# Expert weights fetched a stage earlier, the shift added at the split of gathered rows, and the routing lists built in two parts

## The chip, the cores and the metric

The kernel runs on one core of a Trainium2 chip. The metric is the device time of one execution in microseconds (us), the median over executions. TensorE is written PE, VectorE DVE, ScalarE ACT, GpSimd POOL and SyncE SP, as in the profile.

## The reference, cut to what matters

All data is float32: 512 tokens, width 1024. The first block ends in an output projection `w_o` whose result is added to the residual `x_mid`; that is normalised and modulated, and goes through a mixture of experts. Each token chooses one of 4 groups and two of its 8 experts, so there are 1024 assignments over 32 experts; an expert has three weight matrices of 2 MB each.

```
    x_mid = x + g1 * y
    h2 = modulate(rmsnorm(x_mid, norm_ffn[l]), sh2, sc2)      # h * (1 + scale) + shift
    ...
    def run_block(args):                  # 128 rows of one expert
        tok, e, wt = args
        xb = h[tok]
        y = (jax.nn.silu(xb @ w_g[e]) * (xb @ w_u[e])) @ w_d[e]
        return y.astype(jnp.float32) * wt[:, None]
```

A second block (a mixer and an MLP) follows; the change does not touch it.

## The kernel before, in words

Three stages follow each other: `mixer_stage`, `moe_stage`, `second_stage`. Every matrix product is made in three passes: an operand is split into a rounded part (`hi`, a copy by ACT) and the rest (`lo`, a subtraction by DVE), and PE adds hi*lo, lo*hi and hi*hi (L1535 to L1537 for gate and up, L1546 to L1548 for down). So each weight has to be loaded, split by ACT, split by DVE, and then used.

**Units and blocks.** The experts' weights come in units of 1 MB (a tile of 128x2048); six units make one block: two of gate, two of up, two of down. There are six raw buffers (`RAW = 6`) and four split buffers (`SPLIT = 4`). ACT may split a unit when it has landed and PE has used the unit that held the split buffer (`unit_used`); SP may load into a raw buffer when DVE is done with it (`lo_done`). PE works through the blocks in a loop with two blocks a turn; in it, it does gate of the next block, turns this block's activations and the next gathered rows (transposes), does up of the next block and down of this one. Block b below 32 is the first 128 rows of expert b; an expert with more than 128 rows has further blocks, numbered 32 and up. The number of turns, `last`, is loaded from memory by each engine ahead of its loop.

**The end of the mixer.** The last units of `w_o` give the eight feature tiles of `x_mid`. For each, DVE adds it (L777), ACT scales and squares it, and PE multiplies the scaled tile with the router's weights (`router(c)`, L900). After the last tile come `router(5)` and `router(6)`, the sums of squares (L1003) and `router(7)`. POOL reloads `x_mid` from memory for the residual (L360) when DVE is done with the merged branches (`mlo_done`), and DVE's first L777 waits for that.

**The start of the experts' stage.** PE turns the rows of x back to token order (L1516), ACT copies them out (L1263), DVE multiplies by the row's norm and adds the shift (`token_rows`, L1382), and SP stores the four tiles of 128 tokens to memory (`h2`, L1159). Meanwhile DVE works out who chose which expert, PE sums that up (L1522, L1523), and DVE makes each assignment's rank within its expert, its block and its slot; two one-hot tables multiplied on PE (L1526) give the lists of tokens and of rows per block (`tok_i`, `row_i`). POOL then gathers the rows of a block by an indirect transfer (L1208); PE turns them (L1555), ACT and DVE split them (`x_high` L1279, `x_low` L1458 and L1460), and the first gate product starts. All in-order queues: what stands behind a waiting instruction of an engine waits as well.

## Time and profile before

| | |
|---|---|
| median of 3 executions | 1725.38 us (1722.64 to 1728.64) |
| profiled execution | 1726.99 us, its span 1724.9 us |
| PE busy | 1585.3 us, 92% |
| DVE busy | 1181.1 us, 68% |
| ACT busy | 835.0 us, 48% |
| POOL busy | 185.5 us, 11% |

All times of instructions are counted from the start of the span. The experts' stage begins near 480 us and its last products end near 1080 us. A row of the time line gives start, duration, engine, line, operation, the tile written and the tiles read, how many instructions are merged in the row, and in brackets how long the engine stood idle before it and what released it. Durations overlap a little: successive matmuls of 0.39 us start 0.23 us apart.

### The profile page before, as it was taken

What the parts mean: (1) busy time and instruction counts of PE and PEld (TensorE: products, weight loads), DVE (VectorE), ACT (ScalarE), POOL (GpSimd) and SP (SyncE); (2) the same over time, 40 slices, a digit from 0 to 9 for tenths busy, and PEclk for the clock granted to TensorE, in tenths of its full rate; (3) what the DMA queues carried; (4) which work ended last, traced back from release to release, by engine and by line L of the source; (5) the groups of instructions that cost most, each with busy time, mean ns of one, the idle gap of its engine ahead of it and who ended that gap; (6) DMA issues with size and microseconds to landing.
All of it is one profiled execution on the core that took longest, in us unless ns stands there. A gap on an engine that the chain in (4) does not pass through costs nothing. (4 is left out here: it accounts for less than half of the span.)

```text
span 1724.9 us, 21049 instructions
## 1 busy us (share of the span) xinstructions
PE 1585.3 (92%) x7666; PEld 1303.0 (76%) x7666; DVE 1181.1 (68%) x1406; ACT 835.0 (48%) x912; POOL 185.5 (11%) x173
## 2 busy tenths in 40 slices
PE   7999899979939999999999999397999799999995
PEld 5789677767838888888888888276866588888883
DVE  7787866636368989898888988276666833434346
ACT  2412243362237788888888787242333523222222
POOL 0000000000021232323323231000000000000000
PEclk8999999989969999999999999698999899999998
DMA  8242344423178999999999997533102132323201
GB/s 320 89 155 87 103 147 156 166 74 101 46 285 284 367 369 366 372 378 371 378 367 368 366 369 281 198 110 120 50 27 71 52 100 93 99 96 97 98 25 49
DMA packets 121576, 329.88 MB, mean 191 GB/s; under 512 B 12601, under 2 KB 80313, under 8 KB 96817
## 3 DMA queue, kind: packets, MB, share of 16 engines
q1 hardware_dynamic: 110450, 312.11, 50.0%
q0 software_dynamic: 11072, 17.03, 2.9%
q8 instruction: 36, 0.59, 0.1%
q14 instruction: 18, 0.15, 0.0%
HBM read 333.00 MB, written 20.99 MB: 205 GB/s over the span
## 5 line engine op out<-in xcount | busy, mean ns | idle before, releaser
L1453 DVE TENSOR_TENSOR moe_expert_lo<-moe_expert_raw,moe_expert_hi 128x2048 fp32r<-128x2048 f32 x124 | 281.2, 2289 | 57.5 <-ACT moe_expert_hi L1275 57.5
L1275 ACT ACTIVATE moe_expert_hi<-moe_expert_raw 128x2048 fp32r<-128x2048 f32 x124 | 234.8, 1920 | 25.4 <-PE moe_bank L1548 24.0
L1535 PE MATMUL moe_bank<-moe_expert_lo,moe_x_hi 128*128 128x512 f32 x512 | 202.6, 396 | 0.0
L1536 PE MATMUL moe_bank<-moe_expert_hi,moe_x_lo 128*128 128x512 f32 x512 | 199.7, 390 | 0.0
L1537 PE MATMUL moe_bank<-moe_expert_hi,moe_x_hi 128*128 128x512 f32 x512 | 199.7, 390 | 0.0
L1865 ACT ACTIVATE second_c_hi<-second_c_raw 128x2048 fp32r<-128x2048 f32 x44 | 84.0, 1909 | 162.5 <-PE second_bank L2320 161.2
L2318 PE MATMUL second_bank<-second_cx_lo,second_c_hi 128*128 128x512 f32 x352 | 141.0, 400 | 15.4 <-DVE second_cx_lo L2015 10.2
L827 PE MATMUL mixer_bank<-mixer_h_lo,mixer_w_hi 128*128 128x512 f32 x320 | 132.2, 413 | 10.7 <-DVE mixer_h_lo L577 10.7
L2319 PE MATMUL second_bank<-second_cx_hi,second_c_lo 128*128 128x512 f32 x352 | 138.5, 393 | 0.0
L2320 PE MATMUL second_bank<-second_cx_hi,second_c_hi 128*128 128x512 f32 x352 | 138.3, 393 | 0.0
L2318 PE MATMUL second_bank<-g_lo,second_c_hi 128*128 128x512 f32 x320 | 127.4, 398 | 1.2 <-DVE g_lo L2153 1.2
L1993 DVE TENSOR_TENSOR second_c_lo<-second_c_raw,second_c_hi 128x2048 fp32r<-128x2048 f32 x44 | 100.8, 2290 | 39.1 <-ACT second_c_hi L1865 39.1
L828 PE MATMUL mixer_bank<-mixer_h_hi,mixer_w_lo 128*128 128x512 f32 x320 | 126.7, 396 | 0.0
L829 PE MATMUL mixer_bank<-mixer_h_hi,mixer_w_hi 128*128 128x512 f32 x320 | 126.7, 396 | 0.0
L2320 PE MATMUL second_bank<-g_hi,second_c_hi 128*128 128x512 f32 x320 | 124.7, 390 | 0.0
L2319 PE MATMUL second_bank<-g_hi,second_c_lo 128*128 128x512 f32 x320 | 124.7, 390 | 0.0
L1537 PEld LDWEIGHTS moe_bank<-moe_expert_hi,moe_x_hi 128*128 128x128 f32 x512 | 96.4, 188 | 20.2
L1536 PEld LDWEIGHTS moe_bank<-moe_expert_hi,moe_x_lo 128*128 128x128 f32 x512 | 96.5, 189 | 19.0
L1535 PEld LDWEIGHTS moe_bank<-moe_expert_lo,moe_x_hi 128*128 128x128 f32 x512 | 96.5, 188 | 18.9
L1546 PE MATMUL moe_bank<-moe_expert_lo,moe_a_hi 128*128 128x512 f32 x256 | 99.7, 389 | 2.1 <-DVE moe_a_lo L1475 2.1
L1548 PE MATMUL moe_bank<-moe_expert_hi,moe_a_hi 128*128 128x512 f32 x256 | 99.6, 389 | 0.0
L1547 PE MATMUL moe_bank<-moe_expert_hi,moe_a_lo 128*128 128x512 f32 x256 | 99.6, 389 | 0.0
(405 smaller groups left out, 3186.2 us busy)
## 6 DMA issues: line engine op xcount, KB each, us to landing
moe_expert_raw<-in_w_exp_up_dram SPq DMA_DIRECT2D x64, 1024.0 KB, 7.6
moe_expert_raw<-in_w_exp_down_dram SPq DMA_DIRECT2D x62, 1024.0 KB, 7.3
second_c_raw<-in_w_mlp_dram SPq DMA_DIRECT2D x32, 1024.0 KB, 5.3
moe_shared<-in_w_exp_gate_dram SPq DMA_DIRECT2D x31, 1024.0 KB, 7.1
work<-in_w_exp_gate_dram SPq DMA_DIRECT2D x31, 1024.0 KB, 7.1
mixer_raw<-in_w_in_dram SPq DMA_DIRECT2D x18, 1024.0 KB, 5.1
mixer_raw<-in_w_mod_t_dram SPq DMA_DIRECT2D x16, 1024.0 KB, 4.9
second_c_raw<-in_w_in_dram SPq DMA_DIRECT2D x8, 1024.0 KB, 8.7
```

The costliest lines, as they stand in the source:

```text
L827: pe.matmul(out, a_hi, b_lo, start=first, stop=False)
L828: pe.matmul(out, a_lo, b_hi, start=False, stop=False)
L829: return pe.matmul(out, a_hi, b_hi, start=False, stop=last)
L1275: act_e.activation(w_hi[q][:], raw[r], ACT.Copy).then_inc(hi_done, 1)
L1453: dve.tensor_tensor(w_lo[q][:], raw[r], w_hi[q][:].bitcast(F32), ALU.subtract)\
L1535: pe.matmul(out, x_hi[s][:, c, :], lo[:, k, :], start=(h == 0 and k == 0), stop=False)
L1536: pe.matmul(out, x_lo[s][:, c, :], hi[:, k, :], start=False, stop=False)
L1537: ins = pe.matmul(out, x_hi[s][:, c, :], hi[:, k, :], start=False, stop=(h == 1 and k == 3))
L1993: dve.tensor_tensor(w_lo[slot % SPC][:], raw[slot % RAWC][:], w_hi[slot % SPC][:].bitcast(F32), ALU.subtract).then_inc(lo_done, 1)
L2318: pe.matmul(out, a_hi, b_lo, start=first, stop=False)
L2319: pe.matmul(out, a_lo, b_hi, start=False, stop=False)
L2320: return pe.matmul(out, a_hi, b_hi, start=False, stop=last)
```

## The change

1. **First expert's weights.** The four units of expert 0's gate and up are issued by SP in the mixer stage, behind the last load of `w_o` and a wait for `mlo_done`. They land in `vals` and `kq`, two tiles of the mixer that now outlive it; these also serve as raw buffers 0 to 3 from then on.
2. **Routers.** `router(5)` and `router(6)` are issued inside the last tile's products rather than behind them.
3. **Shift.** Rows are stored as x times the row's norm, by ACT while it copies them out; DVE's `token_rows` is gone. The shift is added to the gathered rows when they are split: as they lie with features on partitions, it is one column per chunk of 128 features, so `x_high` and `x_low` are eight instructions of 128 columns each in place of two of 512.
4. **Short lists first.** The lists for blocks 0 to 31 need only the rank within the expert (a rank of 128 or more matches no slot), so they are built at once. What concerns blocks 32 and up is cut into nine parts and put, with the tokens' gates as a tenth, between the splits of the first six blocks; DVE and PE have these three turns written out, the loop starts at turn 3. Blocks 0 to 27 take their expert number as a constant, so SP does not wait for it.
5. POOL gathers the first three blocks straight by `tok_i`, and makes its tables in another order; the 76 semaphores it clears come after the third gather. ACT and DVE split in another order at the start, and PE multiplies gate of block 0 before it turns the rows of block 1.

```diff
@@ mixer, SP
+            sp.wait_ge(mlo_done, KC)
+            for n, src in enumerate((w["w_exp_gate"], w["w_exp_gate"], w["w_exp_up"], w["w_exp_up"])):
+                sp.dma_start((vals if n < 2 else kq)[:, 2048 * (n % 2):2048 * (n % 2) + 2048], ...)
@@ mixer, PE
+                            if s == NS - 1 and k == 1 and c in (3, 6):
+                                router(KC - 3 if c == 3 else KC - 2)
@@ experts, SP
             for t in range(TC):
-                sp.wait_ge(h2_ready, t + 1)
+                sp.wait_ge(xst_evac, 2 * t + 2)
                 sp.dma_start(dram["h2"][t * 128:(t + 1) * 128, :], h2_rows[:, t, :]).then_inc(h2_stored, 16)
@@ experts, ACT
-                act_e.activation(x_hi[s][:, 0:4, :], bank[0][:], ACT.Copy)
-                act_e.activation(x_hi[s][:, 4:8, :], bank[1][:], ACT.Copy).then_inc(xhi_done, 1)
+                for c in range(KC):
+                    act_e.activation(x_hi[s][:, c, :], bank[c // 4][:, 128 * (c % 4):128 * (c % 4) + 128], ACT.Identity,
+                                     bias=shift[:, c:c + 1]).then_inc(xhi_done, 1)
@@ experts, DVE
+                for c in range(KC):
+                    dve.wait_ge(xhi_done, KC * b + 4 * (c // 4) + 4)
+                    ins = dve.scalar_tensor_tensor(out=x_lo[s][:, c, :],
+                                                   in0=bank[c // 4][:, 128 * (c % 4):128 * (c % 4) + 128],
+                                                   scalar=shift[:, c:c + 1], in1=x_hi[s][:, c, :].bitcast(F32),
+                                                   op0=ALU.add, op1=ALU.subtract)
+            turns(0, (late_blocks, late_firsts, late_slots, late_values))
+            turns(1, (late_ones, late_ones_too, late_experts, late_numbers))
+            turns(2, (late_lists, token_gates))
@@ experts, PE
+            turns(0)
+            turns(1)
+            turns(2, late_list)
```

Three places of the program follow, first as it was and then as it is. On DVE, between the reduction that gives the ranks and the first table of slots, before:

```order
L1394 TENSOR_REDUCE moe_rank<-moe_ranks 128x8 [waits moe_moe_dve_step]
L1396 TENSOR_SCALAR moe_more<-moe_upto 128x32
L1398 SCALAR_TENSOR_TENSOR moe_more<-moe_upto,moe_more 128x32 [waits moe_moe_dve_step] x2
L1400 SCALAR_TENSOR_TENSOR moe_more_end<-ones,moe_more 128x32 [waits moe_moe_dve_step]
...
L1414 TENSOR_TENSOR moe_blk_one<-moe_iota_row,moe_blk 128x384 [waits moe_moe_dve_step]
L1417 TENSOR_TENSOR moe_blk_val<-moe_blk_one,moe_tok_code 128x8x48 [waits moe_moe_dve_step]
L1417 TENSOR_TENSOR moe_blk_val<-moe_blk_one,moe_row_code 128x8x48
L1419 TENSOR_TENSOR moe_slot_one<-moe_iota_row,moe_slot 128x1024
L1382 SCALAR_TENSOR_TENSOR work<-work,r_std,moe_shift 128x1024
L1423 TENSOR_SCALAR moe_tok_i<-moe_bank 128x48 [waits moe_list_ready]
```

And now (`kq` holds the ranks for a while, L1505 is the first split of a weight):

```order
L1412 TENSOR_REDUCE moe_rank<-kq 128x8 [waits moe_moe_dve_step]
L1415 TENSOR_TENSOR moe_slot_one<-moe_iota_row,moe_rank 128x512 [waits moe_moe_dve_step]
L1415 TENSOR_TENSOR moe_slot_one<-moe_iota_row,moe_rank 128x512
L1420 TENSOR_TENSOR moe_gexp<-logits,moe_gmax 128x16
L1421 TENSOR_TENSOR moe_e2<-moe_emax 128x4
L1424 TENSOR_SCALAR moe_tok_i<-moe_bank3 128x32 [waits moe_list_ready]
L1425 TENSOR_SCALAR moe_row_i<-moe_bank3 128x32
L1505 TENSOR_TENSOR moe_expert_lo0<-vals,moe_expert_hi0 128x2048 [waits moe_expert_hi_done]
```

The block planning between L1396 and L1417 has left this place, and so has the multiplication of whole rows (L1382). On PE, where the rows of blocks 0 and 1 are turned and the first gate product starts, before:

```order
L1555 MATMUL moe_bank<-ident,work 128x128 [waits moe_gathered0,moe_xst_evac]
L1555 MATMUL moe_bank<-ident,work 128x128 x7
L1555 MATMUL moe_bank<-ident,work 128x128 [waits moe_gathered1,moe_xlo_done]
L1555 MATMUL moe_bank<-ident,work 128x128 x7
L1535 MATMUL moe_bank<-moe_expert_lo,moe_x_hi 128x512 [waits moe_expert_lo_done]
```

And now:

```order
L1609 MATMUL moe_bank<-ident,work 128x128 [waits moe_gathered0,moe_xst_evac]
L1609 MATMUL moe_bank<-ident,work 128x128 x7
L1589 MATMUL moe_bank<-moe_expert_lo,moe_x_hi 128x512 [waits moe_expert_lo_done,moe_xlo_done]
...
L1609 MATMUL moe_bank<-ident,work 128x128 [waits moe_gathered1]
L1609 MATMUL moe_bank<-ident,work 128x128 x7
```

The gate product no longer stands behind the second gather; the turning of block 1 stands behind the 24 gate products. On SP, at the end of the mixer and the start of the experts' stage, now:

```order
L324 DMA mixer_raw1<-in_w_o_dram 128x8x256 [waits mixer_lo_done]
L327 DMA vals<-in_w_exp_gate_dram 128x2048 [waits mixer_mlo_done]
L327 DMA vals<-in_w_exp_gate_dram 128x2048
L327 DMA kq<-in_w_exp_up_dram 128x2048 x2
...
L1155 DMA moe_shift<-shift_dram 128x8
L1165 DMA h2_rows_dram<-work 128x1024 [waits moe_xst_evac] x4
L1160 DMA work<-in_w_exp_gate_dram 128x2048
L1160 DMA moe_shared<-in_w_exp_gate_dram 128x2048
```

Before, the four units and a fifth stood between the load of the shift and the stores of the rows; now nothing but the shift is ahead of these stores in the stage.

## Rows read from the trace of the kernel before

**Rows 1.** Busy time and instructions of each engine, granted clock and transfers, three stretches

```profile
core 0: us, PE busy (x) PEld busy (x) DVE busy (x) ACT busy (x) POOL busy (x), PEclk, DMA share, GB/s
479.00:519.00 40.00, 11.36 (x57) 10.44 (x58) 27.91 (x72) 14.79 (x19) 11.01 (x17) 0.59 0.82 312
519.00:560.00 41.00, 41.00 (x191) 34.39 (x190) 34.26 (x23) 31.92 (x27) 6.62 (x6) 0.97 0.82 289
560.00:700.00 140.00, 140.00 (x667) 117.77 (x666) 125.11 (x80) 112.96 (x96) 43.62 (x32) 1.00 0.99 368
```

**Rows 2.** Time line of PE, from the mixer's end to the first gate product

```profile
473.43 1.87 PE L900 MATMUL mixer_bank<-mixer_table,work 128*128 128x36 f32 x16
475.13 1.98 PE L1003 MATMUL mixer_bank<-ones,mixer_table 128*128 128x1 f32 x16
476.97 1.90 PE L900 MATMUL mixer_bank<-mixer_table,work 128*128 128x36 f32 x8
479.94 5.51 PE L1516 MATMUL moe_bank<-ident,work 128*128 128x128 f32 x32 [1.07 <-PEq L50]
486.68 0.39 PE L1522 MATMUL moe_bank<-moe_chosen,moe_ones_r 128*128 128x256 f32 x1 [1.23 <-ACT moe_below_r L1268]
496.24 1.95 PE L1526 MATMUL moe_bank<-moe_blk_val,moe_slot_one 128*128 128x96 f32 x8 [9.05 <-DVE moe_slot_one L1419]
511.70 1.95 PE L1555 MATMUL moe_bank<-ident,work 128*128 128x128 f32 x8 [13.52 <-DMA work<-h_rows_dram,moe_tok_col]
517.55 1.94 PE L1555 MATMUL moe_bank<-ident,work 128*128 128x128 f32 x8 [3.90 <-DMA work<-h_rows_dram,moe_tok_col]
519.15 0.78 PE L1535 MATMUL moe_bank<-moe_expert_lo,moe_x_hi 128*128 128x512 f32 x1
```

**Rows 3.** Time line of DVE, 487 to 517 us

```profile
487.53 0.68 DVE L1390 TENSOR_TENSOR_SCAN moe_upto<-moe_not_first,moe_bank 128x256 f32<-128x256 f32 x1
489.16 0.61 DVE L1394 TENSOR_REDUCE moe_rank<-moe_ranks 128x8 f32<-128x256 f32 x1
...
494.96 1.22 DVE L1419 TENSOR_TENSOR moe_slot_one<-moe_iota_row,moe_slot 128x1024 fp32r<-128x1024 f32 x1
...
498.34 2.47 DVE L1382 SCALAR_TENSOR_TENSOR work<-work,r_std,moe_shift 128x1024 f32<-128x1024 f32 x2
...
515.41 0.68 DVE L1460 TENSOR_TENSOR moe_x_lo<-moe_bank,moe_x_hi 128x512 fp32r<-128x512 f32 x1
```

**Rows 4.** Time line of ACT, 483 to 504 us

```profile
483.62 2.62 ACT L1263 ACTIVATE work<-moe_bank 128x512 f32<-128x512 f32 x5 [0.26 <-PE moe_bank L1516]
...
496.40 7.31 ACT L1285 ACTIVATE moe_expert_hi<-moe_expert_raw 128x2048 fp32r<-128x2048 f32 x4 [9.78 <-PEq L1529]
```

**Rows 5.** Time line of POOL, the first two gathers

```profile
505.27 1.93 POOL L1208 DMA_INDIRECT work<-h_rows_dram,moe_tok_col  x1 [5.62 <-DMA h_rows_dram<-work]
...
508.74 2.80 POOL L1208 DMA_INDIRECT work<-h_rows_dram,moe_tok_col  x1 [0.28 <-POOL moe_tok_col L1217]
```

**Rows 6.** Time line of PE in the steady loop, one block apart

```profile
713.56 0.63 PE L1562 MATMUL moe_bank<-ident,work 128*128 128x128 f32 x4
...
731.26 0.63 PE L1562 MATMUL moe_bank<-ident,work 128*128 128x128 f32 x4
```

**Rows 7.** Time line of DVE in the same block, the unit behind x_low

```profile
718.04 2.29 DVE L1453 TENSOR_TENSOR moe_expert_lo<-moe_expert_raw,moe_expert_hi 128x2048 fp32r<-128x2048 f32 x1 [0.51 <-ACT moe_expert_hi L1275]
```

**Rows 8.** Time lines of ACT and DVE: operations of 128 columns, behind one another

```profile
486.10 0.33 ACT L1267 ACTIVATE moe_ones_r<-ones 128x128 fp32r<-128x128 f32 x1
486.30 0.33 ACT L1268 ACTIVATE moe_below_r<-moe_below 128x128 fp32r<-128x128 f32 x1
...
1202.06 0.48 DVE L2117 TENSOR_TENSOR work<-work,second_causal 128x128 f32<-128x128 f32 x2
```

**Rows 9.** Time line of the mixer, the reload of the residual and its users

```profile
435.34 0.75 DVE L777 SCALAR_TENSOR_TENSOR x_mid<-mixer_bank,mod_col,x_mid 128x512 f32<-128x512 f32 x1 [6.71 <-DMA x_mid<-in_x_t_dram]
...
438.11 0.70 ACT L493 ACTIVATE work<-x_mid,s 128x512 f32<-128x512 f32 x1
...
441.53 0.97 PE L900 MATMUL mixer_bank<-mixer_table,work 128*128 128x36 f32 x8
```

More of the change, by code:

```diff
@@ L1242, in _ @@
                                             bounds_check=last_row, oob_is_err=False).then_inc(scattered[s], 16)
+            with pool.Fori(0, 3) as i:
+                turns(i)
+            pool.wait_ge(experts_done, 1)
+            last = pool.value_load(last_i[0:1, 0:1], min_val=15, max_val=NB_MAX // 2 - 1)
+            with pool.Fori(3, last) as i:
+                turns(i)
             for s in range(2):
@@ L1325, in _ @@
                     split_hi(i, s + 1, 3)
+            with act_e.Fori(0, 3) as i:
+                turns(i)
+            act_e.wait_ge(experts_done, 1)
+            last = act_e.value_load(last_i[0:1, 0:1], min_val=15, max_val=NB_MAX // 2 - 1)
+            with act_e.Fori(3, last) as i:
+                turns(i)
             split_hi(last, 0, 4)
@@ L1394, in _ @@
-            dve.tensor_reduce(rank[:], ranks[:].rearrange("p e g -> p g e"), AX.X, ALU.add)
-            counts = upto[:, :, 7:8].rearrange("p e o -> p (e o)")
-            step(dve.tensor_scalar(more[:], counts, 128.0, None, ALU.is_gt))
-            for j in range(2, TC):
-                step(dve.scalar_tensor_tensor(out=more[:], in0=counts, scalar=128.0 * j, in1=more[:],
-                                              op0=ALU.is_gt, op1=ALU.add))
-            step(dve.tensor_tensor_scan(more_end[:], ones[:, 0:32], more[:], 0.0, ALU.mult, ALU.add))
@@ new lines, in _, with slots @@
+            step(dve.tensor_reduce(rank[:], ranks.rearrange("p e g -> p g e"), AX.X, ALU.add))
+            def slots(out, no):
+                return dve.tensor_tensor(out, iota_row[:].unsqueeze(1).to_broadcast([P, no.shape[1], 128]),
+                                         no.unsqueeze(2).to_broadcast([P, no.shape[1], 128]), ALU.is_equal)
+            slots(slot_one[:, 0:4, :], rank[:, 0:4]).then_inc(ones_ready, 1)
+            slots(slot_one[:, 4:8, :], rank[:, 4:8]).then_inc(ones_ready, 1)
@@ L1437, in _, with late_blocks @@
                               emax[:, :, 0:1].rearrange("p t o -> p (t o)"), ALU.subtract).then_inc(gd_ready, 1)
-            dve.wait_ge(experts_done, 1)
-            last = dve.value_load(last_i[0:1, 0:1], min_val=1, max_val=NB_MAX // 2 - 1)
+            dve.wait_ge(list_ready, 1)
+            dve.tensor_scalar(tok_i[:, 0:32], bank[3][:, 0:32], 1024.0, None, ALU.add).then_inc(first_rows_ready, 1)
+            dve.tensor_scalar(row_i[:, 0:32], bank[3][:, 32:64], 2048.0, None, ALU.add)
+            def late_blocks():
+                counts = upto[:, :, 7:8].rearrange("p e o -> p (e o)")
+                step(dve.tensor_scalar(more[:], counts, 128.0, None, ALU.is_gt))
+                for j in range(2, TC):
+                    step(dve.scalar_tensor_tensor(out=more[:], in0=counts, scalar=128.0 * j, in1=more[:],
+                                                  op0=ALU.is_gt, op1=ALU.add))
+                step(dve.tensor_tensor_scan(more_end[:], ones[:, 0:32], more[:], 0.0, ALU.mult, ALU.add))
+                step(dve.tensor_tensor(first[:], more_end[:], more[:], ALU.subtract))
@@ L1489, in _, with turns @@
             split_lo(0, 0, 3)
-            with dve.Fori(0, last) as i:
+            def turns(i, once=()):
                 for s in range(2):
@@ L1495, in _ @@
                     x_low(s, b + 2)
+                    for part in once[2 * s:2 * s + 1]:
+                        part()
                     split_lo(i, s, 5)
@@ L1500, in _ @@
                     split_lo(i, s + 1, 2)
+                    for part in once[2 * s + 1:2 * s + 2]:
+                        part()
                     split_lo(i, s + 1, 3)
+            turns(0, (late_blocks, late_firsts, late_slots, late_values))
+            turns(1, (late_ones, late_ones_too, late_experts, late_numbers))
+            turns(2, (late_lists, token_gates))
+            dve.wait_ge(experts_done, 1)
+            last = dve.value_load(last_i[0:1, 0:1], min_val=15, max_val=NB_MAX // 2 - 1)
+            with dve.Fori(3, last) as i:
+                turns(i)
             split_lo(last, 0, 4)
@@ L1574, in _, with late_list, turns @@
                 gate_like(bank[4][:], 0, 2 + h, h).then_inc(unit_used, 1)
-            pe.wait_ge(experts_done, 1)
-            last = pe.value_load(last_i[0:1, 0:1], min_val=1, max_val=NB_MAX // 2 - 1)
-            with pe.Fori(0, last) as i:
+            def late_list():
+                pe.wait_ge(late_ready, 1)
+                for g in range(8):
+                    ins = pe.matmul(bank[6][:, 0:32], slot_late[:, g, :], late_val[:, g].rearrange("p j n -> p (j n)"),
+                                    start=(g == 0), stop=(g == 7))
+                ins.then_inc(late_listed, 1)
+            def turns(i, once=None):
                 for s in range(2):
@@ L1596, in _ @@
                         down_like(s, q, h).then_inc(unit_used, 1)
+            turns(0)
+            turns(1)
+            turns(2, late_list)
+            pe.wait_ge(experts_done, 1)
+            last = pe.value_load(last_i[0:1, 0:1], min_val=15, max_val=NB_MAX // 2 - 1)
+            with pe.Fori(3, last) as i:
+                turns(i)
             pe.wait_ge(xlo_done, 2 * last + 2)
```

273 lines of the change are left out of this document (139 added, 134 removed).

## The prediction

> **What bounds the kernel now.** I read the busy times by stretch first. In the experts' loop PE is busy for all of 140 us at a granted clock of 1.00 (2.4 GHz), while DVE has 125.11 and ACT 112.96 us of work; from 519 to 560 PE is already busy for 41.00 of 41 us. From 479 to 519, though, PE has 11.36 us of work in 40 at a granted clock of 0.59 [rows 1]. So from its first gate product at 519.15 the stage is a line of PE work without a gap, and a microsecond saved ahead of it is saved at the end, as long as DVE and ACT keep up.
>
> Then PE's time line ahead of that product: it waits 9.05 us for DVE's slot table, 13.52 us for the first gathered rows, 3.90 us for the second [rows 2]. DVE's time line shows what the 9 us are: the ranks are done at 489.77, the slot table starts at 494.96 (block planning, 5.2 us) and takes 1.22 us [rows 3]. POOL's shows the 13.5: the lists are there at about 498.4 (DVE's next row starts at 498.34), but the gather starts at 505.27, after the wait for the stored rows, which in turn wait for DVE's last two `token_rows`, done at 500.81 [rows 3, 5]. The gather takes 6.43 us from its start to PE's start at 511.70, and the second, started at 508.74, 8.8 us [rows 2, 5].
>
> In the loop a block takes 731.26 - 713.56 = 17.70 us [rows 6]. DVE's share of that is 125.11/140 of it, 15.82 us, and ACT's 14.28 us [rows 1]; so DVE has 1.88 us a block to spare and ACT 3.42. The tightest hand-over is the unit behind `x_low`: DVE is done with it at 720.33 [rows 7]. PE starts on it 36 products ahead of 731.26, and successive products start 0.23 us apart: 731.26 - 8.28 = 722.98. That is a lead of 2.7 us.
>
> **The change part by part.** I count on the clock of the profiled execution (1726.99 us, span 1724.9), which is 1.6 us above the median of 1725.38.
>
> *The mixer's end.* Two routers (1.87 us at most) move ahead of the last tile's end, and what they hid, the chain from the tile to its squares, shows now; in exchange half of the sums (1.98/2) fill part of it [rows 2]. Worst +0.9. Best -0.9, if the last router, now nearer to the dense products, runs in the 0.97 us it has elsewhere and not in 1.90 [rows 2, 9], with nothing lost. I take +0.3. The stage then starts at 479.94 as before, and the 0.3 is added at the end.
>
> *Lists.* PE's transposes end at 485.45 (479.94 + 5.51). The two count products started at 486.68 because they waited for ACT's table, and the scan at 487.53 [rows 2, 3]; ACT now makes that table first, so they start at 485.5 and the scan at 486.1. Scan to ranks is 2.24 us as before (487.53 to 489.77): 488.35. The first half of the slot table, half of 1.22, is done at 489.0. From PE's start on the lists (496.24) to the tokens' row (just ahead of 498.34) it was 2.2 us [rows 2, 3]: 491.2 now.
>
> *Stored rows.* ACT's copies end at 486.24 (483.62 + 2.62) [rows 4] and now are what is stored. From the end of the last `token_rows` to the gather was 4.46 us [rows 3, 5], so they are stored at 490.7; four stores closer together could make it 492. The shift's load has lost its part in this. Both waits of POOL thus end near 491.2, 14 us sooner than 505.27.
>
> *First gather.* 6.43 us as before; bounds 5.5 and 8.8, that of the second one, since a fifth and sixth unit are on the way then. I take 6.4, as the four earlier units no longer compete: PE turns the rows at 497.7 (POOL's start at 491.3), done at 499.65 with the same 1.95. ACT by then has split three units: it starts at 490.3 at 1.83 us a unit (7.31/4) [rows 4] with some 1.7 us of exponentials between, 497.5.
>
> *Split with the shift.* Before, 513.65 to 516.09, 2.44 us [rows 2, 3]. No row has these very instructions. Pieces of 128 columns start 0.20 us apart on ACT and on DVE, and last 0.33 and 0.28 [rows 8]. ACT's eight and DVE's last four in line are 12 pieces: 2.4 to 3.6 us. I take 2.8, nearer to the spacing, since the pieces wait for nothing in between. The first gate product is then at 502.45, against 519.15: -16.7.
>
> *What PE has in addition.* The turning of block 1's rows lay ahead of 519.15 and lies behind now, among dense products: 0.9, like the eight small ones of a router [rows 9]; 1.94 at most [rows 2]. The late list is eight small products more: 0.9 again. The first gate products now follow an idle PE: from 519 to 560 the clock took 3% of 41 us, 1.2 us [rows 1]; I take 1.8, +0.6 (0 to +1.5).
>
> *The late parts on DVE.* 5.2 us of planning, 1.2 us of slots [rows 3] and some 3.5 us of small operations, about 10 us in six blocks. DVE's spare time there is 1.88 us less what the longer `x_low` takes. Eight pieces at 0.20 to 0.28 are 1.6 to 2.2 us for 1.2: +0.4 to +1.0, I take +0.5. Six blocks then have 8.3 us. The 1.7 us that lack are covered by the 2.7 us lead of the steady loop, but at the start that lead is not built up: the unit behind `x_low` is late by the longer `x_high` and by the part. I take 1.0 us of stall, bounds 0 and 4.
>
> *The rest of the loop.* The unit behind `x_low` comes 0.7 us later of 2.7 (ACT's eight pieces for 1.0 us); PE stays the bound, and nothing is added. This work is hidden by PE's products only; without this cover it would be 0.7 us a block.
>
> The Trainium skill speaks against this edit: "VectorE: DVE Perf Modes", section "The TRN2 errata", says that both engines pay a fixed cost per instruction and advises pieces of 512 elements or more. By its table I estimate 0.26 us a piece from PSUM on DVE and 0.25 on ACT, so 2.1 and 2.0 us in all, and a block of 16.7 us for DVE, still under 17.7. By that rule, too, the time would come out the same.
>
> *Sum:* -16.7 + 0.9 + 0.9 + 0.6 + 1.0 + 0.3 = **-13.0 us**. From the median: **1712.4 us**. Its own range, with the bounds (split +0.8, gather -0.9 to +2.4, stall -1.0 to +3.0, mixer -1.2 to +0.6), is 1708.5 to 1718.
>
> **The rivals.**
>
> *The late parts are not absorbed.* DVE becomes the bound in the first six blocks, and every part is paid in full less little: 6 us and not 1. For it: 10 us against 8.3. Against it: the lead, and PE's own first four units are split when it starts. Time 1717.5. Chance 0.10.
>
> *The early weights delay the residual.* DVE's first L777 waited 6.71 us for the reload of `x_mid`, to 435.34, and ACT had the scaled tile at 438.81, 2.7 us ahead of PE's `router(0)` at 441.53 [rows 9]. The 4.2 MB issued now at the same moment are 11.4 us at 368 GB/s [rows 1]. If the reload shares evenly with all of them, it lands at up to 446.7, and PE stands for up to 8.7 us: 1721. Against it: they stand on SP's queue behind a load of `w_o` that shared with the reload before as well, so most of the reload is over when they start. It decides from 2.7 us of delay on. Chance 0.10, half way: 1716.5. The Trainium skill, "DMA: Bandwidth & Descriptors", section "Issuing engines are not separate DMA queues", says that transfers interleave on the same 16 engines whoever issues them, which is this rival's side.
>
> *The start is not shortened as counted.* The gather comes 4 us or more later than I have it, because the stores or the two units behind them fill the queues; with the stalls less than 5 us remain. Time 1721. For it: the second gather's 8.8 us. Chance 0.06.
>
> *Slower.* The pieces of the split make DVE the bound in all 32 blocks. A block of DVE is 15.82 - 1.22 + 8p, with p the time of a piece; it passes 17.70 at p = 0.39, it eats the 13 us at 0.44 and makes the kernel slower by more than 0.3% at 0.46; at 0.50 it is 28.8 us, 1741. For it: each piece has a wait and a column of `shift` to read. Against it: the longest row of such a size is 0.33 us, on ACT [rows 8]. Chance 0.04.
>
> **How the numbers follow.** The forecast has 0.70, the rivals 0.10, 0.10, 0.06 and 0.04. 0.3% is 5.2 us, about what a measurement of this kernel can tell from no change. Faster by more: the forecast, the first rival and most of the second: 0.88. Within: 0.07, from the second and third. Slower: the last and what I did not think of, 0.05. The range of 1707.5 to 1719 holds the forecast's own, the first rival and half of the second.
>
> **What would show it.** In the new profile: POOL's first gather starts near 491 and PE's first gate product near 502.5; the block in the loop stays at 17.70 us; DVE's and ACT's pieces start about 0.2 us apart; PE has under 2 us of idle time in the six blocks, always before a product that waits for a `lo` unit; DVE's first L777 stays near 435.3, and the first `router(0)` near 441.5. The prediction is wrong if PE idles in the loop, if the gather takes 9 us or more, or if the mixer's end comes later.

## The result, and the profile after

| | before | changed |
|---|---|---|
| median | 1727.47 us (1722.64 to 1728.81, 6 executions) | 1720.22 us (1715.00 to 1723.57, 6 executions) |
| ratio | | 0.9958, 95% interval 0.9941 to 0.9976 |
| profiled execution, its span | 1726.99 us, 1724.9 us | 1721.53 us, 1719.8 us |

The kernel is 7.25 us faster, not 13.0, and 1720.22 lies above the range. About 2 us of the distance to 1712.4 is the base: the median of before is 1727.5 here, not 1725.38. The interval allows a gain of 4.1 to 10.2 us, so 13.0 is excluded. The rest is in the steps.

By stretch, the changed kernel, as in [rows 1]:

```profile
core 0: us, PE busy (x) PEld busy (x) DVE busy (x) ACT busy (x) POOL busy (x), PEclk, DMA share, GB/s
479.00:519.00 40.00, 24.12 (x106) 21.08 (x107) 25.46 (x56) 24.20 (x36) 9.84 (x15) 0.67 0.68 246
519.00:560.00 41.00, 40.07 (x187) 32.99 (x187) 39.77 (x49) 35.64 (x41) 7.08 (x6) 1.00 0.86 313
560.00:700.00 140.00, 140.00 (x669) 117.55 (x669) 135.99 (x148) 119.70 (x144) 55.68 (x31) 1.00 0.98 368
```

PE has 24.12 us of work in the first 40 now (11.36 before); DVE has 39.77 us in the 41 behind, it was 34.26. PE's time line from the mixer's end, against [rows 2]:

```profile
473.11 0.95 PE L1009 MATMUL mixer_bank<-ones,mixer_table 128*128 128x1 f32 x8
474.77 1.81 PE L1009 MATMUL mixer_bank<-ones,mixer_table 128*128 128x1 f32 x8 [0.72 <-ACT mixer_table L501]
476.44 1.90 PE L907 MATMUL mixer_bank<-mixer_table,work 128*128 128x36 f32 x8
479.41 6.46 PE L1570 MATMUL moe_bank<-ident,work 128*128 128x128 f32 x32 [1.07 <-PEq L52]
489.17 1.91 PE L1580 MATMUL moe_bank<-moe_blk_val,moe_slot_one 128*128 128x64 f32 x8 [3.07 <-DVE moe_slot_one L1415]
499.93 1.94 PE L1609 MATMUL moe_bank<-ident,work 128*128 128x128 f32 x8 [8.84 <-DMA work<-h_rows_dram,moe_tok_i]
505.43 0.80 PE L1589 MATMUL moe_bank<-moe_expert_lo,moe_x_hi 128*128 128x512 f32 x1 [3.56 <-DVE moe_x_lo L1497]
```

The wait for the slot table is 3.07 us (9.05), that for the first rows 8.84 (13.52), and the one behind the second gather is gone. New are 3.56 us for the split, and in the mixer 0.72 us for ACT's square of the last tile, behind which eight sums take 1.81 us and not 0.95. The first gate product is at 505.43 and not at 502.45. DVE, ACT and POOL there, against [rows 3 to 5]:

```profile
491.12 0.19 DVE L1424 TENSOR_SCALAR moe_tok_i<-moe_bank 128x32 int32<-128x32 f32 x1 [1.24 <-PE moe_bank L1580]
491.87 4.49 DVE L1505 TENSOR_TENSOR moe_expert_lo<-vals,moe_expert_hi 128x2048 fp32r<-128x2048 f32 x2 [0.46 <-ACT moe_expert_hi L1300]
503.21 2.16 DVE L1497 SCALAR_TENSOR_TENSOR moe_x_lo<-moe_bank,moe_shift,moe_x_hi 128x128 fp32r<-128x128 f32 x8 [6.85 <-ACT moe_x_hi L1294]
```

```profile
501.97 2.18 ACT L1294 ACTIVATE moe_x_hi<-moe_bank,moe_shift 128x128 fp32r<-128x128 f32 x8 [4.91 <-PE moe_bank L1609]
```

```profile
492.18 2.95 POOL L1219 DMA_INDIRECT work<-h_rows_dram,moe_tok_i  x1 [9.53 <-DVE moe_tok_i L1424]
```

The lists are ready at 491.3 (predicted 491.2, but from a stage that starts 0.5 later). POOL no longer waits for stored rows, but it starts only 0.87 us behind the lists, and its gather takes 2.95 us to issue (1.93), beside DVE's first splits. ACT's eight pieces take 2.18 us, 0.27 each, DVE's 2.16.

Then the loop: PE's turning of activations one block apart, and the two waits it has before, against [rows 6]; and DVE around the steady block, against [rows 7]:

```profile
534.34 0.50 PE L1600 MATMUL moe_bank<-moe_expert_lo,moe_a_hi 128*128 128x512 f32 x1 [0.15 <-DVE moe_expert_lo L1491]
553.11 0.50 PE L1600 MATMUL moe_bank<-moe_expert_lo,moe_a_hi 128*128 128x512 f32 x1 [0.78 <-DVE moe_expert_lo L1491]
...
633.35 0.63 PE L1616 MATMUL moe_bank<-ident,work 128*128 128x128 f32 x4
...
651.05 0.63 PE L1616 MATMUL moe_bank<-ident,work 128*128 128x128 f32 x4
```

```profile
636.09 2.16 DVE L1497 SCALAR_TENSOR_TENSOR moe_x_lo<-moe_bank,moe_shift,moe_x_hi 128x128 fp32r<-128x128 f32 x8
638.93 2.29 DVE L1491 TENSOR_TENSOR moe_expert_lo<-kq,moe_expert_hi 128x2048 fp32r<-128x2048 f32 x1 [0.68 <-ACT moe_expert_hi L1289]
```

651.05 - 633.35 = 17.70 us, as before. The mixer's reload, against [rows 9], came on time:

```profile
433.01 0.75 DVE L782 SCALAR_TENSOR_TENSOR x_mid<-mixer_bank,mod_col,x_mid 128x512 f32<-128x512 f32 x1 [6.53 <-DMA x_mid<-in_x_t_dram]
```

```profile
439.39 0.97 PE L907 MATMUL mixer_bank<-mixer_table,work 128*128 128x36 f32 x8
```

From there on I use four stretches between landmarks of PE's time line, as spans from 0 also hold whatever the earlier stages did (the first `router(0)` came anywhere from 437.55 to 442.18 in the fourteen profiles of the table; `e` labels are experiments, `b2` is before once more). "Stage" is its first transpose on PE. "Slow" counts the products in the low-clock spacing (0.43 us for 0.23) from the first gate product on, "above 17.70" is what each block takes more between turnings of activations. All in us.

| | router(0) to stage | stage to gather (issue) | to rows turned | to first gate product | gate to first turning (slow) | blocks above 17.70, in order | gate to last turning |
|---|---|---|---|---|---|---|---|
| before | 38.41 | 25.33 (1.93) | 31.76 | 39.21 | 17.41 (4) | 0 | 559.80 |
| b2 | 37.51 | 25.84 (2.12) | 32.71 | 39.69 | 18.17 (8) | 0 | 560.57 |
| changed | 40.02 | 12.77 (2.95) | 20.52 | 26.02 | 19.06 (8) | .45 1.07 .13 .09 .92 | 564.12 |
| e1 changed | 38.42 | 10.98 (1.10) | 17.32 | 22.82 | 19.48 (10) | .44 1.06 .11 .09 .92 | 564.49 |
| e11 changed | 39.61 | 10.85 (1.10) | 16.89 | 22.38 | 19.57 (10) | .45 1.06 .11 .14 .92 | 564.64 |
| e2 routers back | 37.51 | 12.77 (2.96) | 20.52 | 26.01 | 19.08 (8) | .44 1.08 .11 .10 .92 | 564.12 |
| e3 quiet gathers | 39.23 | 11.22 (1.10) | 17.01 | 22.51 | 19.87 (12) | .46 1.05 .11 .10 .92 | 564.90 |
| e4 both | 37.52 | 12.87 (1.10) | 16.76 | 22.26 | 19.29 (9) | .44 1.10 .08 .10 .92 | 564.32 |
| e5 no prefetch | 40.05 | 19.45 (1.10) | 28.56 | 34.06 | 20.07 (13) | .44 1.08 .11 .14 .92 | 565.15 |
| e6 two pieces | 39.03 | 11.45 (1.09) | 17.32 | 21.90 | 18.75 (6) | 0 0 0 0 .92 | 562.06 |
| e7 no late parts | 40.08 | 12.70 (2.95) | 20.27 | 25.77 | 19.10 (8) | 0 | 561.49 |
| e8 prefetch alone | 37.52 | 25.25 (2.66) | 32.49 | 38.55 | 17.09 (3) | 0 | 559.48 |
| e9 ten blocks | 38.35 | 11.20 (1.10) | 17.28 | 22.78 | 19.74 (11) | .42 .03 .00 .01 0 .37 0 0 .92 | 563.87 |
| e10 both again | 38.26 | 11.30 (1.10) | 17.63 | 23.13 | 19.65 (11) | .44 1.07 .12 .10 .92 | 564.69 |

### The profile page after: what moved, and what is told of

It reads as the page before. It is cut to its first block and busy times, and to the rows that moved or that the text cites. A ratio compares the mean times of both kernels' runs of the same rounds, so it can differ in the third digit from the quotient of the medians.

```text
span 1719.8 us, 21145 instructions
## 1 busy us (share of the span) xinstructions
PE 1590.6 (92%) x7674; PEld 1305.0 (76%) x7674; DVE 1205.8 (70%) x1599; ACT 867.3 (50%) x1104; POOL 218.8 (13%) x169
## 5 line engine op out<-in xcount | busy, mean ns | idle before, releaser
L1491 DVE TENSOR_TENSOR moe_expert_lo<-kq,moe_expert_hi 128x2048 fp32r<-128x2048 f32 x62 | 141.8, 2287 | 16.2 <-ACT moe_expert_hi L1289 16.1
L1491 DVE TENSOR_TENSOR moe_expert_lo<-vals,moe_expert_hi 128x2048 fp32r<-128x2048 f32 x62 | 141.7, 2288 | 9.3 <-ACT moe_expert_hi L1289 9.3
L1289 ACT ACTIVATE moe_expert_hi<-vals 128x2048 fp32r<-128x2048 f32 x62 | 118.9, 1920 | 17.8 <-PE moe_bank L1602 17.8
L1289 ACT ACTIVATE moe_expert_hi<-kq 128x2048 fp32r<-128x2048 f32 x62 | 120.2, 1939 | 0.0
```

The costliest lines, as they stand in the source:

```text
L1289: act_e.activation(w_hi[q][:], raw[r], ACT.Copy).then_inc(hi_done, 1)
L1491: dve.tensor_tensor(w_lo[q][:], raw[r], w_hi[q][:].bitcast(F32), ALU.subtract)\
```

## The experiments

### The changed kernel again, and two of its sore places mended

**e1**: no edit. 

> The changed kernel as it is, timed in more rounds. The profile of it stood 9.4 us ahead of the kernel before at the end of the experts' loop and 5.1 us at the end of the span; in between, PE ran at the lower clock in three places where it had not before. Theory A, those places fall by chance: in this profile the lead at the end of the experts' loop is again 9.4 us within 1, the places of the lower clock are others, and the medians differ by 8 to 10 us. Theory B, a later stage gives time back by itself: the medians differ by about 5 us and the profile loses 3 us or more behind the loop again, at the same places.

**e2**: the routers behind the last tile again.

```diff
-                            if s == NS - 1 and k == 1 and c in (3, 6):
-                                router(KC - 3 if c == 3 else KC - 2)
...
+            router(KC - 2)
```

> Routers 5 and 6 are back behind the last tile; everything else is the changed kernel. Theory A (moving them exposed the chain from the last tile to its squares): from the first router product of the third tile to the first transposes of the experts' stage it takes 38.4 us as in the kernel before, against 40.0 in the changed one; 1.6 us less at the end. Rival (the 1.6 us are the clock's chance, the move costs nothing): the stretch stays near 40.

**e3**: DVE's first splits wait for a semaphore that POOL raises in an instruction behind its second gather.

```diff
@@ POOL, behind the second gather
+            pool.sem_inc(gathers_out, 1)
@@ DVE, ahead of first_lo(0)
+            dve.wait_ge(gathers_out, 1)
```

> DVE waits with its first two weight splits until POOL has issued the first two gathers (one semaphore more); the rest is the changed kernel. Theory A (POOL's issue of 2.95 us is drawn out by DVE's splits that run beside it): the first gather is issued in 1.0 to 1.1 us, the rows are there 2 us sooner after its start (5.8 instead of 7.75), the first gate product 1.5 to 2 us sooner; DVE's splits end near 499 and still stand ahead of x_low. Rival (the gather is late because of the transfers in flight): the issue may be shorter, the landing stays 7.5 us or more from the start.

**e4**: e2 and e3 together. 

> Both edits, routers back and quiet gathers. Theory A: the two add up, 3 to 3.5 us less than the changed kernel at the first gate product, and a median 11 to 13 us below the kernel before. Rival: with an earlier start the splits of the next units are late, PE waits in the first two blocks for what it gained, and the end of the experts' loop is less than 2 us ahead of the changed kernel's.

Measured, on one chip: e1 1718.20 us, 0.9942 (0.9923 to 0.9962); e2 1719.32, 0.9950 (0.9932 to 0.9969); e3 1716.55, 0.9932 (0.9912 to 0.9951); e4 1715.70, 0.9931 (0.9909 to 0.9953). The intervals overlap, so the times do not tell them apart; the stretches do, in part.

For e1 neither theory held as a whole. Its lead over before at the last turning is 13.3 us and not 9.4 (the last turning starts at 1078.95 before, at 1069.55 in the first profile of the changed kernel, at 1065.62 in e1), the medians differ by 10.1, and the profile loses 4.8 us behind the loop, as theory B had it. For e2 theory A held in the stretch (37.51, 0.9 less even than its 38.4) and not in the time, which is 1.1 us above e1's and not 1.6 below.

The gathers of e1:

```profile
489.29 1.10 POOL L1219 DMA_INDIRECT work<-h_rows_dram,moe_tok_i  x1 [7.73 <-DVE moe_tok_i L1424]
490.69 2.15 POOL L1219 DMA_INDIRECT work<-h_rows_dram,moe_tok_i  x1 [0.30 <-issue]
```

and DVE beside them:

```profile
489.66 4.49 DVE L1505 TENSOR_TENSOR moe_expert_lo<-vals,moe_expert_hi 128x2048 fp32r<-128x2048 f32 x2 [1.14 <-ACT moe_expert_hi L1300]
```

POOL began 0.37 us ahead of DVE's first subtraction and took 1.10; the second gather began inside it and took 2.15. In the first profile of the changed kernel POOL began 0.31 us behind it and took 2.95. Which course the unedited kernel takes goes with PE's level ahead of it: in e1 the 32 transposes took 5.33 us and the list products 1.24, against 6.46 and 1.91. As e1 and e11 have 1.10 without any edit, e3's 1.10 and its first gate product at 22.51 show nothing of the edit. The pair that does is e2 and e4, both with the slow transposes (6.45 and 6.55 us). First e2, then e4:

```profile
489.62 2.96 POOL L1218 DMA_INDIRECT work<-h_rows_dram,moe_tok_i  x1 [9.52 <-DVE moe_tok_i L1423]
```

```profile
489.31 4.49 DVE L1504 TENSOR_TENSOR moe_expert_lo<-vals,moe_expert_hi 128x2048 fp32r<-128x2048 f32 x2 [0.46 <-ACT moe_expert_hi L1299]
```

```profile
488.43 1.10 POOL L1219 DMA_INDIRECT work<-h_rows_dram,moe_tok_i  x1 [9.62 <-DVE moe_tok_i L1425]
```

```profile
488.71 4.49 DVE L1506 TENSOR_TENSOR moe_expert_lo<-vals,moe_expert_hi 128x2048 fp32r<-128x2048 f32 x2 [1.05 <-POOLq L1230]
```

In e4 DVE waits for POOL's semaphore and begins 0.28 us behind POOL, not 0.31 ahead of it: 1.10 us for 2.96, the rows come 3.89 us behind the gather's start for 7.75, and the first gate product is at 22.26 for 26.01. The edit does not keep DVE away from both gathers: in e3 and e4 DVE begins 0.44 and 0.28 us behind the first one, and the second runs beside its subtraction, in 2.23 and 2.07 us.

These rows fit an issue that stands until DVE's subtraction is over and not one that is slowed all along. A subtraction takes 2.29 us, so the one of e2 ends at 491.60 and the gather's issue at 492.58, 0.98 behind; for the second gather of e1 it is 491.95 and 492.84, 0.89. Over the fourteen profiles 170 gathers of rows began while such a subtraction ran, its two inputs in SBUF: 162 ended 0.89 to 0.98 us behind its end, eight 3.12. The 254 that began beside one of the pieces of `x_low`, which read PSUM, took 1.02 to 1.04, and the 23 that began with DVE idle 0.98 to 1.10. The Trainium skill, "GPSIMD Engine Reference", section "8. Key points", says that POOL shares its interfaces to SBUF with DVE, and that DVE instructions with two inputs there contend for them; these rows agree.

### Before once more

**b2**: no edit. 

> The kernel before once more, for a second profile. From the last turning of activations to the start of the last product its first profile has 7.60 us, and from the second stage's first product to the span's end 619.0 us; all five profiles of changed kernels have 9.1 to 9.2 and 621.4 to 621.9. Theory A, the first profile of before is the exception in these two places: now about 9.2 and 621.5, with the start and the loop as they were (gather start 25.3, first gate product 39.2 us behind the stage's start, 559.8 us from there to the last turning), so a span near 1728. Theory B, the change brings the lower clock there: again 7.6 and 619, a span near 1725.

1728.28 us, a single execution. From the start of the last turning to the start of the last product it has 9.67 us and not 8.05 (the expectation counts from a landmark 0.45 later), and the second stage takes 622.1 and not 619.0: theory A. What the first comparison of profiles seemed to show behind the loop, some 4 us given back, is in before as well. The first product of the last down unit in b2, and the window of the next microseconds:

```profile
1078.32 0.62 PE L1546 MATMUL moe_bank<-moe_expert_lo,moe_a_hi 128*128 128x512 f32 x1 [2.08 <-DVE moe_a_lo L1475]
```

```profile
1078.00:1082.00 4.00, 3.68 (x9) 2.94 (x10) 0.19 (x1) 0.00 (x0) 0.99 (x1) 0.57 0.08 26
```

And the same in the first profile of before:

```profile
1081.66 0.49 PE L1546 MATMUL moe_bank<-moe_expert_lo,moe_a_hi 128*128 128x512 f32 x1 [2.07 <-DVE moe_a_lo L1475]
```

```profile
1082.00:1085.00 3.00, 3.00 (x15) 2.47 (x14) 0.00 (x0) 0.00 (x0) 0.46 (x1) 1.00 0.10 34
```

Behind the same wait of 2.07 to 2.08 us PE was granted 0.57 in one and 1.00 in the other. It is one program, so the lower clock there needs no change to it. 9.6 to 9.7 us stand in nine of the eleven profiles with the changed lists and in one of the three without, so a small share of the change's own is not excluded.

### One half of the start at a time

**e5**: the changed kernel with the four units issued at the stage's start again.

```diff
@@ mixer, SP
-            for n, src in enumerate((w["w_exp_gate"], w["w_exp_gate"], w["w_exp_up"], w["w_exp_up"])):
-                sp.dma_start((vals if n < 2 else kq)[...], ...)
@@ experts, SP, ahead of the stores of the rows
+            for n, src in enumerate((wg, wg, wu, wu)):
+                expert_unit(None, n, src, 0, n % 2)
```

> The changed kernel, but the four units of expert 0 are issued at the start of the experts' stage again, ahead of the stores of the rows, as before. Theory 1, the early weights are the larger part of the gain: the stores share the transfer engines with four units (4.2 MB, 11.4 us at 368 GB/s), the gather starts 8 to 11 us later than 11 to 13 us behind the stage's start, and the time is near that of before (1726 to 1729). Theory 2, the short lists and the rows without the shift are the larger part: the gather starts at most 3 us later; the first gate product, which needs one unit split, comes 2 to 4 us later, and the time is 1720 to 1722. A rival of both: the units land late, PE stands for the second and the third of them in the first block, and the loss is above the shift of the first gate product.

**e8**: the converse, the kernel before with those four units (and the tiles they land in) moved to the mixer stage. 

> The kernel before, with the four units of expert 0 issued in the mixer stage and nothing else changed. Putting them back into the changed kernel had cost 8.0 us up to the first gate product. Theory 1, the early weights pay only together with the short lists and the rows without the shift: the last two rows are still ready 20.9 us behind the stage's start and the tokens' lists 18.3 to 19.2, so the gather starts at 22.5 to 25 (25.3 and 25.8 before) and the first gate product at 36 to 39 (39.2 and 39.7); time 1 to 3.5 us less than before. Theory 2, the early weights are worth their 8 us by themselves: the gather starts near 18 to 20, the first gate product near 31 to 32, time 7 to 9 us less than before.

e5: 1729.29 us, 1.0012 (0.9999 to 1.0026). e8: 1728.02 us, 1.0005 (0.9993 to 1.0017). Neither is faster; the whole change gives 0.9942 to 0.9958. POOL's first gather in e5:

```profile
501.23 1.10 POOL L1216 DMA_INDIRECT work<-h_rows_dram,moe_tok_i  x1 [16.20 <-DMA h_rows_dram<-work]
```

Its lists were there at 493.47 + 0.19; it stood 7.6 us longer for the stored rows. The four stores landed 15.2 to 19.2 us behind the stage's start, behind 4.2 MB of weights, where they land at 5.3 to 10.3 in the changed kernel. The rows took 9.11 us, where they take 3.89 to 7.75 in the other profiles with the changed lists. In e8:

```profile
502.94 2.66 POOL L1209 DMA_INDIRECT work<-h_rows_dram,moe_tok_col  x1 [4.65 <-DMA h_rows_dram<-work]
```

```profile
496.97 2.47 DVE L1383 SCALAR_TENSOR_TENSOR work<-work,r_std,moe_shift 128x1024 f32<-128x1024 f32 x2
```

The four units are out of the way, but DVE finishes the rows only at 499.44, behind the planning; the gather is 3.50 us behind that, 25.25 from the stage's start as before.

e5 does have its first gate product 5.4 us earlier than before (34.06 against a mean of 39.45). It loses as much in the mixer's end and the first blocks (40.05 and 565.15), where the rest of the change costs what it costs in the changed kernel. e8 has 0.9 us (38.55). So theory 1 held for both in the main: the early weights alone give 0.9 us at this landmark, the rest alone 5.4, both 15.7. In e8 the gather's 25.25 is just outside the 22.5 to 25 expected, and the time is 1 us above before's and not 1 to 3.5 below.

### What the first blocks lose

**e6**: two pieces of 512 columns for `x_high` and `x_low`, the shift left out of the computation.

```diff
-                for c in range(KC):
-                    act_e.activation(x_hi[s][:, c, :], ..., ACT.Identity, bias=shift[:, c:c + 1]).then_inc(xhi_done, 1)
+                act_e.activation(x_hi[s][:, 0:4, :], bank[0][:], ACT.Copy)
+                act_e.activation(x_hi[s][:, 4:8, :], bank[1][:], ACT.Copy).then_inc(xhi_done, 1)
```

(and likewise on DVE). 

> The changed kernel with the gathered rows split in two instructions of 512 columns each on ACT and on DVE, as before, with the shift left out of the computation. Theory 1, the eight pieces cost only at the start: from the first turning of gathered rows to the first gate product 5.5 us become 4.5 to 4.7; from there to the last turning 564.1 stays within 0.5 us (17.70 us a block in the steady loop, the one wait of 0.8 us for DVE stays), time 1 us less than the changed kernel. Theory 2, the longer split is what makes the first blocks late: the wait of 0.8 us goes as well and the stretch falls to 563.0 or less, time 2 us less or more.

**e7**: without the parts for blocks 32 and up; the number of turns is a constant, the lists of blocks 32 to 47 are copies.

```diff
-            turns(0, (late_blocks, late_firsts, late_slots, late_values))
-            turns(1, (late_ones, late_ones_too, late_experts, late_numbers))
-            turns(2, (late_lists, token_gates))
+            turns(0)
+            turns(1)
+            turns(2, (token_gates,))
```

> The changed kernel without the work on blocks 32 and up that it spreads over six blocks on DVE, and without PE's late list: the number of turns is a constant, and the lists of the blocks 32 to 47 are copies of other blocks' lists, so these blocks work on other rows. Theory 1: from the first gate product to the last turning 564.1 us become 561.3 to 562.4, as the wait of 0.8 us for DVE and the eight products of the late list (0.9 us) go; DVE is busy some 8 to 10 us less between the first gate product and the seventh block; the start is as it was; time 1.7 to 2.8 us less than the changed kernel. Theory 2, these parts are absorbed and what is lost in this stretch is the turning of block 1's rows and the lower clock of the first products: 564.1 stays within 1.0 us (the late list's 0.9), and the time within 1 us.

e6: 1716.70 us, 0.9942 (0.9922 to 0.9962). e7: 1717.19 us, 0.9945 (0.9926 to 0.9964). The times do not stand out from e1's 0.9942, so neither expected gain in time is shown; the stretches do stand out. Without the parts no block is over 17.70: they cost 2.66 us, 0.92 of it the late list's eight products, where predicted. With two pieces and all the parts, only the 0.92 is left. So the other 1.74 us need both, the parts and the longer pieces. DVE of the changed kernel in the block of the 0.78 us wait, which starts with PE's turning:

```profile
542.64 0.63 PE L1616 MATMUL moe_bank<-ident,work 128*128 128x128 f32 x4
```

```profile
541.40 0.42 DVE L1437 TENSOR_TENSOR kq<-moe_chosen,moe_first 128x256 f32<-128x256 f32 x1
541.86 0.65 DVE L1438 TENSOR_REDUCE moe_blk<-kq 128x8 f32<-128x256 f32 x1
542.53 2.29 DVE L1491 TENSOR_TENSOR moe_expert_lo<-vals,moe_expert_hi 128x2048 fp32r<-128x2048 f32 x1
...
547.54 2.15 DVE L1497 SCALAR_TENSOR_TENSOR moe_x_lo<-moe_bank,moe_shift,moe_x_hi 128x128 fp32r<-128x128 f32 x8
549.61 0.17 DVE L1441 TENSOR_SCALAR moe_fl<-moe_rank 128x8 f32<-128x8 f32 x1
...
550.77 2.29 DVE L1491 TENSOR_TENSOR moe_expert_lo<-kq,moe_expert_hi 128x2048 fp32r<-128x2048 f32 x1
```

Two parts, 1.13 us from 541.40 and 1.16 from 549.61, lie between the starts of units, the unit ends at 553.06, 10.42 us behind PE's turning in that block, and PE starts its down product at 553.11. It is DVE's own queue that is late: DVE is never idle from 525 to 554, and ACT is done with its eight pieces at 546.38, 1.16 us ahead of the start of `x_low`:

```profile
544.20 2.18 ACT L1294 ACTIVATE moe_x_hi<-moe_bank,moe_shift 128x128 fp32r<-128x128 f32 x8 [0.27 <-PE moe_bank L1609]
```

In e6 `x_low` is 1.28 us, 0.87 shorter, and the same unit ends 8.04 us behind the turning (543.74, 535.70):

```profile
535.70 0.63 PE L1613 MATMUL moe_bank<-ident,work 128*128 128x128 f32 x4
```

```profile
541.45 2.29 DVE L1490 TENSOR_TENSOR moe_expert_lo<-kq,moe_expert_hi 128x2048 fp32r<-128x2048 f32 x1
```

The ten parts take 8.4 us of DVE in the changed kernel, and they lie two by two in five blocks and not in six: 2.3 us in the first, 1.9 in the second. In the stretches theory 1 held for e7 and theory 2 for e6. What e7 had wrong is DVE's busy time up to the seventh block, 122.86 and 117.18 us: 5.7 less, not 8 to 10. At the start, two pieces also shorten turning to gate product, 5.50 to 4.58 us, as expected.

### One part per block

**e9**: e4, with one part per block over ten blocks. **e10**: e4 again. **e11**: the changed kernel a third time.

```diff
-                    for part in once[2 * s:2 * s + 1]:
+                    for part in once[s:s + 1]:
...
-            turns(0, (late_blocks, late_firsts, late_slots, late_values))
-            turns(1, (late_ones, late_ones_too, late_experts, late_numbers))
-            turns(2, (late_lists, token_gates))
+            turns(0, (late_blocks, late_firsts))
...
+            turns(4, (late_lists, token_gates))
```

> The version with both edits (routers behind the last tile, DVE's first splits of weights behind the issue of the first two gathers), and with the ten late parts spread over ten blocks, one each, and no longer over six. Theory 1, the wait of 0.8 us in the second block comes from two parts falling into one block: it goes, the stretch from the first gate product to the last turning falls from 564.3 to 563.3 to 563.6, time 0.8 us less than with both edits alone. Theory 2, the first block's late start of the splits makes it: the wait stays, the stretch and the time do not move.

> The version with both edits again, to stand beside the ten blocks on one chip. It was 0.9931 of before; the same within its interval is expected, 1714 to 1717 us.

> The changed kernel a third time, with a third profile. Theory 1, the start of its stage has two courses by the clock: with the transposes in 5.3 us the gather is issued in 1.10 us and the first gate product is 22.8 us behind the stage's start, with the transposes in 6.4 us it is issued beside DVE's splits in 2.95 us and the product is at 26.0. One of the two is expected, and nothing between. Theory 2, the issue's duration has nothing to do with what DVE does beside it: another combination. Time 1716 to 1721 us either way.

e9: 1713.74 us, 0.9920 (0.9906 to 0.9933). e10: 1718.07 us, 0.9944 (0.9930 to 0.9959). e11: 1717.48 us, 0.9946 (0.9933 to 0.9959). In e9 the second block is 0.03 over 17.70 and not 1.07; the ninth pays the list. So two parts in one block made the wait, as theory 1 had it. Its stretch is 0.82 us shorter than e10's with as many slow products (11), but 563.87 is above the 563.3 to 563.6 expected. The 4.3 us between the medians are more than the profile explains (five and six executions, spreads of 8 and 7 us). e9 has the lowest median of the kernels here, but e4, which is e10's kernel, has 0.9931 (0.9909 to 0.9953), and the two intervals overlap: a better time is not shown. e10 is 1.1 us above the 1714 to 1717 expected. e11 took the course of e1: transposes in 5.21 us, the gather in 1.10, the first gate product at 22.38, as theory 1 had it. The two courses belong to the issue, though, and not to the transposes, which take 5.6 to 5.8 us in e3, e6, e9 and e10.

## Why the prediction was wrong

**The mechanism was right**: the stage gets its lists and rows earlier, PE's line of products starts earlier, the loop stays at 17.70 us, the residual is not delayed, the split costs nothing behind the first blocks. The sum was too large in three terms, each by about 1 us:

- **Mixer's end, +0.3, at worst +0.9.** With the routers behind the last tile seven profiles have 37.5 to 38.4 us from the first `router(0)` to the stage, mean 37.9; with them inside it seven have 38.4 to 40.1, mean 39.5: +1.6, above the bound. The early weights have no part in it, as e8 has 37.52 with them. The step that failed is this term and its bound. It counted the chain that the routers had hidden, and that showed, as a wait of 0.72 us in all seven. Where PE's clock did not fall behind the wait, in e1, it came to 0.9 (38.42 against 37.51). Left out was the clock behind the wait: the eight sums took 1.81 to 1.87 us in three profiles and 1.40 in a fourth, 1.05 in the rest. The last router went slow (1.67 to 1.90) in six of these seven and in three of the other seven (1.80 to 1.90), and took 1.06 in the rest. Whether the wait itself lowers the clock is not shown.
- **First gate product, -16.7.** The first profile has 26.02 us from the stage's start against 39.21, -13.2; e1 and e11 have 22.82 and 22.38. Mean of three changed against two of before: 23.74 - 39.45 = -15.7. I had it 22.51 behind the stage's start. The step that failed in all three is the split: 12 pieces taken as 2.8 us, near the spacing of 0.20 in [rows 8], where these pieces start 0.27 apart and it took 3.56. What is ahead of it failed in the first profile alone. There the gather started 1.4 us later than I had it (the lists 0.6 by the slower transposes and list products, POOL 0.87 behind them and not 0.1), and its rows landed 7.75 us behind that, not 6.4. The 6.43 of before had an issue of 1.93 beside DVE's splits in it, and I took it over without asking what DVE would be doing; the issue was 2.95 now. In e1 and e11 the rows took 6.34 and 6.04, and the lists were ready 1.2 us earlier than I had them, which hid POOL's 0.87 and the split. That these two come within 0.3 us of my 22.51 is luck.
- **What PE has in addition in the loop, +0.9 +0.9 +0.6 +1.0 = +3.4.** Measured 564.42 (three profiles) against 559.95 (before, b2, e8), +4.5. Block 1's turning: 19.06 - 18.17 = 0.89 with eight slow products in both; late list 0.92. These two were exact. Stalls 1.74 and not 1.0: the same spacing of 0.20 gave `x_low` +0.5 us where it has +0.87, so DVE has 1.0 us a block to spare and not 1.4, and the ten parts lie in five blocks. The clock: 4, 8 and 3 slow products became 8, 10 and 10, 0.2 us each, +0.9 and not +0.6.

+1.6 - 15.7 + 4.5 = -9.6 us, against -7.3, -10.0 and -9.3 by the three ratios (times 1727). What is left between these is behind the loop: from the last turning to the span's end 645.9, 650.6 and 648.9 without the changed lists, 650.2, 650.8 and 650.5 with them (and 647.7 in e5, which has them too). Whether those 2 us are chance, as the spread suggests, stays open.

**The rivals.** "Late parts not absorbed" had the right place and too high a price (6; 1.74). "Early weights delay the residual" did not occur: DVE's wait for it is 6.53 us, 6.71 before. "Start not shortened as counted" wants the gather four microseconds later. In the first profile it started 1.4 and its rows were there 2.8 later than I had them, in e1 and e11 they were earlier. "Pieces make DVE the bound": a piece is 0.27 us, far from 0.39. The 0.26 us a piece that I had estimated by the Trainium skill, "VectorE: DVE Perf Modes", section "The TRN2 errata", was nearer than my spacing of 0.20, on which the sum went. The same section's advice of pieces of 512 elements or more agrees with 1.74 us lost in the first blocks, where DVE has other work, and it made no difference to the 17.70 us behind them.

**The range.** 1720.22 lies 1.2 us above it; the changed kernel's 1718.20 (e1) and 1717.48 (e11) lie inside, with before at 1728.30 and 1727.02 beside them. The bounds that I listed add up to 1719.2 at the top and not to 1718. The base was 2 us low, and three terms missed in the same direction.

## What to carry to other kernels

Two waits that run side by side have to be cleared together: here the rows waited for DVE's planning and for the queue of 4.2 MB. The early weights alone brought the first gate product forward by 0.9 us, the rest alone by 5.4, both by 15.7, and only the whole change gained time, 7 to 10 us. When work is put into the spare time of a loop, subtract first what the same change has already taken from that spare time, and count block by block. A gather that is issued just ahead of a long DVE subtraction was out 1.9 us sooner than one issued just behind its start (e4, e2). Where a prefix is latency with little work, give each group of small products both prices (eight took 1.24 or 1.91 us here), and compare stretches between landmarks of several profiles, not one.

## What the runs showed of the hardware

- The issue of an indirect gather of 128 rows took 0.98 to 1.10 us with DVE idle at its start, also where a 128x2048 subtraction of DVE began 0.28 to 0.44 us later. When such a subtraction was running, 162 of 170 issues ended 0.89 to 0.98 us behind its end: 2.95 us when it was 0.31 us old (the same in e2 and e7), 2.15 when it was 1.03 us old. Beside pieces that read PSUM it took 1.02 to 1.04.
- An `Identity` with a bias of one column, 128x128 from PSUM, takes 0.27 us on ACT, the `scalar_tensor_tensor` on DVE the same (2.18 and 2.16 us for eight); two copies of 512 columns took 1.0 to 1.1 and two subtractions 1.3.
- The 32 transposes of one program took 5.2 to 6.5 us, and the eight list products 1.24 or 1.91, by the clock that PE was granted (0.50 of 2.4 GHz, 1.2 GHz, from 478 to 484 us in the first profile of the changed kernel and 0.72 in e1, with the same mixer work ahead).
- Four stores of 512 KB issued behind 4.2 MB of loads held the gather back for 7.6 us behind its lists; with those loads out of the way (the changed kernel) they landed at 10.3 us at the latest behind the stage's start, ahead of the lists, and POOL did not wait for them.
